# Hybrid GLA/SWA/MoE layer: LayerNorm 1 in two VectorE operations, packed router weights, GLA tiles scaled into buffers of their own

### What is the reference?

```python
z = x @ w_in[i]
...
a = gla_mixer(gq, gk, gv, glr, gr, gla_gate_up[i], gla_gate_b[i], gla_norm_g[i])
b = swa_mixer(sq, sk, sv, swa_sinks[i], rel_table)
...
merged = gate_a * (a @ w_branch_gla[i]) + gate_b * (b @ w_branch_swa[i])
x1 = layer_norm(DEEPNORM_ALPHA * x + merged @ w_out[i], ln1_g[i], ln1_b[i])
y = hier_moe(x1, router_group_w[i], router_group_b[i], router_expert_w[i],
             router_expert_b[i], expert_w_gate[i], expert_w_up[i], expert_w_down[i])
ple = (p[i] @ w_ple[i]) * jax.nn.sigmoid(x1 @ w_ple_gate[i] + ple_gate_b[i])
x = layer_norm(DEEPNORM_ALPHA * x1 + y + ple, ln2_g[i], ln2_b[i])
```

### What was edited?

- **GLA rows.** `finish_a` writes its scaled tile to `a_out` (the room of the `bst` buffers) and no longer over the tile it read; GpSimd issues the next loads of a buffer pair without waiting for the store, and the store after them. VectorE's wait for all stores before the second channel slice is gone.
- **LayerNorm 1.** ScalarE's normalising pass and VectorE's two passes (gain, bias) become two VectorE operations: (y - mean) * gain, then * rstd + bias. ScalarE keeps the square root. A tile's transposes follow one pass later instead of two.
- **Router.** Its weights come early to a tile of their own; ScalarE and VectorE pack their high part in columns 0 to 35 and their low part in columns 64 to 99 of one block, so that half of the tokens takes 16 matmuls (high and low activations by the packed block) instead of 24. The first half stands right after the second slice of `w_out`, the other after the second gate pass. The logits' two parts are added by VectorE. The choice is cut in three and stands after the evacuations of gate passes 2, 3 and 4; `place` moves from pass 2 to pass 4; the embedding's matmuls of pass 0 move behind pass 1.
- **Loads.** The gate's slices, the embedding's weights and the first tiles of `p` are issued during the second slice of `w_out`; a piece of x1 is loaded back after its own store.
- **End.** The order of the last tiles is 6, 0, 7, 1, ... instead of 0, 6, 7, 1, ...; ScalarE takes a square root of one column before them.

```diff
...
-        bst = [take(SL) for _ in range(4)]
+        a_out = [take(D) for _ in range(2)]
+        bst = [v[:, h * SL:(h + 1) * SL] for v in a_out for h in range(2)]
...
-        ORDER = (0, NT - 2, NT - 1) + tuple(range(1, SUMMED))
+        ORDER = (NT - 2, 0, NT - 1) + tuple(range(1, SUMMED))
...
                         sp.dma_start(ln_b, bcast(a["ln1_b"], D)).then_inc(ln_ld, 16)
+                        with nc.allow_non_contiguous_dma(reason="a router's few columns"):
+                            sp.dma_start(rt_raw[:, :, 0:NG], a["router_group_w"][0].rearrange("(k p) n -> p k n", p=P)
+                                         ).then_inc(ln_ld, 16)
+                            for g in range(NG):
+                                sp.dma_start(rt_raw[:, :, NG + EPG * g:NG + EPG * (g + 1)],
+                                             a["router_expert_w"][0, g].rearrange("(k p) n -> p k n", p=P)
+                                             ).then_inc(ln_ld, 16)
+                    if (i, t) == (1, 1):
+                        load_slice(S_PG, cols(a["w_ple_gate"][0], 0))
+                    if (i, t) == (1, 3):
+                        load_slice(S_PG + 1, cols(a["w_ple_gate"][0], SL))
+                    if (i, t) == (1, NT - 3):
+
+                        sp.wait_ge(x1_ready[0], 2)
+                        sp.wait_ge(x1_ready[1], 2)
+                        sp.dma_start(wple, a["w_ple"][0].rearrange("(k p) n -> p k n", p=P)).then_inc(pw_ld, 16)
+                        sp.dma_start(pg_bc, bcast(a["ple_gate_b"], D)).then_inc(pw_ld, 16)
+                        for u in range(2):
+                            load_p(u)
...
                 pool.wait_ge(a_ok[j], t // 2 + 1)
-                pool.dma_start(a_d[t * P:(t + 1) * P, :], fin_o[j]).then_inc(a_st[j], 16)
                 if t + 2 < NT:
                     pool.dma_start(fin_r[j], r_d[(t + 2) * P:(t + 3) * P, :]).then_inc(o_ld[j], 16)
-                    pool.wait_ge(a_st[j], 16 * (t // 2 + 1))
                     pool.dma_start(fin_o[j], o_d[(t + 2) * P:(t + 3) * P, :]).then_inc(o_ld[j], 16)
+                pool.dma_start(a_d[t * P:(t + 1) * P, :], a_out[j]).then_inc(a_st[j], 16)
...
-            slice_tokens(S_WO + 1, B_WO + NT // 2, after=lambda t: transpose_x1(t - 2) if t > 1 else None)
-            transpose_x1(NT - 2)
-
-            to_channels(S_RT, 0, 0, B_RT, True, False)
+
+            def router_logits(h):
+
+                pe.wait_ge(tp_lo, TL_M + NT * (h + 1))
+                for k in range(KC):
+                    for x in acts:
+                        ins = pe.matmul(bank(6 + h), blk_h[:, k, :], x[:, k, h * SL:(h + 1) * SL],
+                                        start=k == 0 and x is act_h, stop=k == KC - 1 and x is act_l)
+                ins.then_inc(rt_mm, 1)
+            slice_tokens(S_WO + 1, B_WO + NT // 2, after=lambda t: transpose_x1(t - 1) if t else None)
+            pe.wait_ge(rt_lo, 2)
+            router_logits(0)
             transpose_x1(NT - 1)
-            pe.wait_ge(tp_lo, TL_X1)
-            to_channels(S_RT, 0, 1, B_RT, False, True)
-            for b in range(2):
-                pe.wait_ge(pj_free[b], B_PG + 1)
-            for t in range(NT):
-                ins = pe.transpose(bank(2 + t // 4)[:, (t % 4) * P:(t % 4 + 1) * P], lgT[:, t * P:(t + 1) * P], ident)
-            ins.then_inc(lg_tp, 1)
...
+            def embed(i, t):
+
+                if i == 0:
+                    pe.wait_ge(p_ev, t + 1)
+                pe.wait_ge(pp_free[t % 2], i * (NT // 2) + t // 2 + 1)
+                for k in range(PKC):
+                    ins = pe.matmul(bank(4 + t % 2), pT[:, k, t * P:(t + 1) * P],
+                                    wple[:, k, i * SL:(i + 1) * SL], start=k == 0, stop=k == PKC - 1)
+                ins.then_inc(pp_done[t % 2], 1)
...
+                        router_logits(1)
+                        embed(0, 0)
+                        embed(0, 1)
+                        pe.wait_ge(rt_hi, 3)
+                        for u in range(NT):
+                            ins = pe.transpose(bank(6 + u // 4)[:, (u % 4) * P:(u % 4 + 1) * P],
+                                               lgT[:, u * P:(u + 1) * P], ident)
+                        ins.then_inc(lg_tp, 1)
+                        transpose_p(2)
+                    else:
+                        embed(i, t)
...
+            act.wait_ge(ln_ld, 16 * (4 + NG))
+            func(blk_h[:, 0:KC, :], cst[:, None, K_ONE:K_ONE + P].to_broadcast([P, KC, P])).then_inc(act_own, 1)
+            act.wait_ge(act_own, own.done())
+            func(blk_h[:, 0:KC, 0:NLOG], rt_raw).then_inc(rt_hi, 1)
+
+            for t in range(NT):
                 if t == NT - 1:
-                    split(S_RT, B_WO + NT - 1, NLOG)
-                if t < NT:
-                    act.wait_ge(ln_v, t + 1)
-                    func(rstd[:, t:t + 1], rstd[:, t:t + 1], ACT.Sqrt).then_inc(ln_s, 1)
-                    act.wait_ge(ln_r, t + 1)
-                    if t > 1:
-                        act.wait_ge(x1_ready[t % 2], t // 2)
-                    func(xn[t % 2], y_n[:, t, :], ACT.Identity, bias=nmr[:, t:t + 1], scale=rstd[:, t:t + 1]
-                         ).then_inc(xn_ok, 1)
-                if t > 1:
+                    split(S_PG, B_WO + NT - 1)
+                act.wait_ge(ln_v, t + 1)
+                func(rstd[:, t:t + 1], rstd[:, t:t + 1], ACT.Sqrt).then_inc(ln_s, 1)
+                if t:
                     for h in range(2):
-                        tile_high(t - 2, h, 4 * NT + 2 * (t - 2) + h + 5)
-
+                        tile_high(t - 1, h, 4 * NT + 2 * (t - 1) + h + 5)
+
+            def logits_out(h):
+                act.wait_ge(rt_mm, h + 1)
+                func(lgT[:, h * SL:(h + 1) * SL], bank(6 + h)).then_inc(rt_hi, 1)
+            logits_out(0)
...
+                        act.wait_ge(x1_ready[1], NT // 2)
+                        evac_p(0)
+                        evac_p(1)
+                        logits_out(1)
+                        evac_p(2)
+                    if i == 0 and 0 < t and t + 2 < NT:
                         evac_p(t + 2)
+                    if (i, t) == (0, 3):
+                        act.wait_ge(r_mx, 1)
+                        func(g_e, g_e, ACT.Exp).then_inc(r_ex, 1)
+                        act.wait_ge(r_dif, 1)
+                        func(e_mx[1], e_mx[1], ACT.Exp).then_inc(r_e2, 1)
...
+            func(f_sd[:, 0:1], f_eps, ACT.Sqrt).then_inc(act_own, 1)
+            act.wait_ge(act_own, own.done())
...
                 if t == 0:
                     dve.wait_ge(gu_ld, 48)
+                    dve.wait_ge(tp_lo, TL_B)
+                if t > 1:
+                    dve.wait_ge(a_st[j], 16 * (t // 2))
                 for h in range(GH):
                     cut = slice(h * GV, (h + 1) * GV)
-                    dve.scalar_tensor_tensor(fin_o[j][:, cut], fin_o[j][:, cut], ssq[:, t, h:h + 1], fin_r[j][:, cut],
+                    dve.scalar_tensor_tensor(a_out[j][:, cut], fin_o[j][:, cut], ssq[:, t, h:h + 1], fin_r[j][:, cut],
                                              ALU.mult, ALU.mult).then_inc(dve_own, 1)
                     dve.wait_ge(dve_own, own.done())
-                dve.tensor_tensor(fin_o[j], fin_o[j], ng_bc, ALU.mult).then_inc(a_ok[j], 1)
+                dve.tensor_tensor(a_out[j], a_out[j], ng_bc, ALU.mult).then_inc(a_ok[j], 1)
...
-                if (i, h, c) == (1, 0, 0):
-                    for b in range(2):
-                        dve.wait_ge(a_st[b], 16 * (NT // 2))
                 gated(mT[:, i * CPS + c, h * SL:(h + 1) * SL], 0, B_WS, j, m)
                 if (i, h) == (0, 0) and c < 2:
                     for q in range(2 * c + 12, 2 * c + 14):
                         b_low(q)
                 if i == 0 and 4 * h + c:
                     finish_a(4 * h + c - 1)
-                if i == 0 and 4 * h + c == NT - 1:
+                if (i, h, c) == (1, 0, 0):
                     finish_a(NT - 1)
...
-            def gain_x1(t):
-                j = t % 2
-                dve.wait_ge(xn_ok, t + 1)
-                dve.tensor_tensor(xn[j], xn[j], ln_g, ALU.mult).then_inc(dve_own, 1)
+            def x1_low(t):
...
+            def mixed(i, t):
+                j, n = t % 2, i * (NT // 2) + t // 2
+                piece = y_n[:, t, i * SL:(i + 1) * SL]
+                dve.wait_ge(xp_ld[j], 16 * (n + 1))
+                dve.wait_ge(pj_done[j], B_WO + n + 1)
+                dve.scalar_tensor_tensor(piece, xpc[j], ALPHA, bank(j), ALU.mult, ALU.add).then_inc(pj_free[j], 1)
+                dve.wait_ge(pj_free[j], B_WO + n + 2)
+                dve.bn_stats(stats[:, t, i, :], piece).then_inc(dve_own, 1)
+                dve.wait_ge(dve_own, own.done())
+
+            def normalised(t):
+                j, c = t % 2, slice(t, t + 1)
+                dve.bn_aggr(mv[:, t, :], stats[:, t].rearrange("p i s -> p (i s)")).then_inc(dve_own, 1)
+                dve.wait_ge(dve_own, own.done())
```

(116 more changed lines are left out.)

165 lines of the change are left out of this document (60 added, 105 removed).

### Where does the old version spend its time?

How to read it: one execution, slowest core, us unless ns; L and a number is a source line. 1 busy time by engine, 2 the same in 40 slices (tenths; PEclk the granted TensorE clock), 3 DMA queues, 4 the chain that set the end, 5 groups by cost and what they waited for, 6 DMA issues and landing times.

```text
span 1856.2 us, 28073 instructions
## 1 busy us (share of the span) xinstructions
PE 1768.6 (95%) x8542; PEld 1430.3 (77%) x8542; DVE 1046.9 (56%) x1294; ACT 867.1 (47%) x1123; POOL 243.3 (13%) x346
## 2 busy tenths in 40 slices
PE   7999999999999999959999889989999999999985
PEld 6888888888888777748887666768888888888862
DVE  3114555541111243653453755289999999999946
ACT  3132322321223555413231331078888888888834
POOL 0011222211100000110000004022112111121100
PEclk9999999999999999989999999999999999999997
DMA  6242323331234324673323442679999999999747
GB/s 253 97 122 100 122 76 121 121 119 63 90 116 148 115 100 154 233 270 102 108 74 120 145 150 68 221 293 426 394 386 386 390 386 391 391 385 388 301 163 275
DMA packets 116684, 388.34 MB, mean 209 GB/s; under 512 B 23826, under 2 KB 31250, under 8 KB 92051
## 3 DMA queue, kind: packets, MB, share of 16 engines
q1 hardware_dynamic: 90466, 315.26, 45.8%
q0 software_dynamic: 26160, 72.31, 10.8%
HBM read 335.21 MB, written 69.14 MB: 218 GB/s over the span
## 4 chain that ended last, share of the span: by engine, by line
PE 85%; DMA 5%; DVE 5%; ACT 2%; issue 2%; another core or an unknown queue 1%; SPq 0%; DVEq 0%; ACTq 0%; POOL 0%; POOLq 0%
PE ps L888 45%; PE ps L1184 18%; PE ps L1207 9%; PE ps L1052 2%; PE ps L987 2%; DMA a_n<-arena 2%; PE ps L1140 1%; PE ps L1014 1%; PE ps L1065 1%; PE ps L1158 1%; DMA arena<-o_n 1%; PE ps L939 1%; DMA y_n<-arena 1%; PE ps L1194 1%; PE ps L1003 1%
## 5 line engine op out<-in xcount | busy, mean ns | idle before, releaser
L1272 ACT ACTIVATE act_h<-arena 128x1024 fp32r (+2 forms) x292 | 293.0, 1014 | 77.2 <-PE ps L1207 39.0
L888 PE MATMUL ps<-act_h,wgt_h 128*128 128x512 f32 x768 | 305.2, 397 | 23.0 <-DVE wgt_l L1642 11.1
L2034 DVE TENSOR_TENSOR act_l<-arena,act_h 128x1024 fp32r<-128x1024 f32 x256 | 307.3, 1221 | 15.2 <-ACT act_h L1272 7.6
L888 PE MATMUL ps<-act_l,wgt_h 128*128 128x512 f32 x768 | 301.1, 392 | 0.0
L888 PE MATMUL ps<-act_h,wgt_l 128*128 128x512 f32 x768 | 301.0, 392 | 0.0
L1272 ACT ACTIVATE arena<-ps 128x512 f32<-128x512 f32 (+5 forms) x245 | 143.2, 602 | 331.4 <-PE ps L888 271.0
L1272 ACT ACTIVATE wgt_h<-arena 128x1024 fp32r (+3 forms) x220 | 222.1, 1035 | 88.6 <-PE ps L888 72.4
L1642 DVE TENSOR_TENSOR wgt_l<-arena,wgt_h 128x1024 fp32r<-128x1024 f32 (+2 forms) x92 | 102.5, 1144 | 276.8 <-ACT wgt_h L1272 272.6
L888 PE MATMUL ps<-wgt_h,act_h 128*128 128x512 f32 (+1 forms) x640 | 250.1, 391 | 4.9 <-DVE wgt_l L1642 4.9
L1272 ACT ACTIVATE arena<-arena 128x512 f32<-128x512 f32 (+4 forms) x131 | 74.9, 585 | 368.8 <-DVE arena L1687 121.3
L888 PE MATMUL ps<-wgt_h,act_l 128*128 128x512 f32 (+1 forms) x640 | 244.1, 381 | 0.0
(11 more groups left out here) (184 smaller groups left out, 2483.5 us busy)
## 6 DMA issues: line engine op xcount, KB each, us to landing
arena<-in_expert_w_gate SPq DMA_DIRECT2D x64, 1024.0 KB
arena<-in_expert_w_up SPq DMA_DIRECT2D x64, 1024.0 KB
arena<-in_expert_w_down SPq DMA_DIRECT2D x64, 1024.0 KB
arena<-in_w_in SPq DMA_DIRECT2D x12, 2048.0 KB, 9.9
z_t<-arena POOLq DMA_DIRECT2D x56, 256.0 KB, 2.3
arena<-z_t SPq DMA_DIRECT2D x40, 256.0 KB, 3.2
arena<-y_n SPq DMA_DIRECT2D x16, 512.0 KB, 8.0
kv_n<-arena POOLq DMA_DIRECT2D x24, 256.0 KB, 2.3
```

Source lines behind the costliest of these rows:

```text
L888: ins = pe.matmul(out, left(x, k), right(y, k), start=k == 0 and (x, y) == (0, 0), stop=k == KC - 1 and x == 1)
L1272: return act.activation(out, in_, f, **kw)
L2034: dve.tensor_tensor(dst[:, w * c:w * (c + 1), :], arrived(src, m, b, slice(w * c, w * (c + 1))), f(high[:, w * c:w * (c + 1), :]), ALU.sub ...
```

### What were the times without the change?

| what | value |
|---|---|
| time, median of 3 runs | 1855.03 us (1854.14 to 1856.03) |
| the profiled execution: time | 1857.94 us |
| the profiled execution: span | 1856.2 us |
| TensorE matmul busy | 1768.6 us (95%) |
| VectorE busy | 1046.9 us (56%) |
| ScalarE busy | 867.1 us (47%) |
| GpSimd busy | 243.3 us (13%) |
| granted TensorE clock, mean | 0.983 |

### What happened to the run time?

Faster: a run takes 2.3% less time than it did.

The changed kernel takes 1811.97 us (median of 4 runs, 1808.81 to 1814.43) against 1855.1 us before (4 runs). The ratio is 0.9767, 95% interval 0.9749 to 0.9784: 43.2 us less (1855.1 x 0.0233), with 40.1 to 46.6 us in the interval. The profiled execution's span fell by 49.5 us, from 1856.2 to 1806.7 us; the timed runs are the measure, and the trace tells where its own 49.5 us come from.

The account below looks back on a forecast made before the run. The prediction took TensorE (busy 95% of the span) to bound the kernel. Its terms summed as 1855.0 - 16 - 20 - 1.5 + 4 - 1.3, near 1820; it said 1821 us, range 1810 to 1836.

Parts of the forecast that it names:

- The GLA rows: GLA rows: output buffers of their own take four store latencies off the chain, low parts 1 to 4 us late; gain 16 us.
- LayerNorm's loop: Loop with LayerNorm: the shorter chain per tile gives perhaps 1.5 us more.
- From the last output pass to the second gate pass: There, half of the router covers most of the last tile's LayerNorm, the rest returns about 8 us; gain 20 us.
- The placement: Gate passes: the choice delays VectorE, which starts the placement late, so the eighth pass waits; loss about 4 us.
- The end: Near the kernel's end: ScalarE's table load of 1.28 us moves off the chain; gain about 1.3 us.
- The rival, a late placement that holds the experts up to 1862 us: Spread choice delays placement, slot naming and first gather; experts start over 35 us later, about 1862 us; chance of slower 0.03.

### Why was the prediction right, and where its terms were off?

Forecast were 1821 us and a range of 1810 to 1836; measured were 1811.97 us. The direction and the main mechanism were right: TensorE bounds the kernel, and the change pays mostly by what it takes out of TensorE's waits (35.1 us less idle time of the 49.5 us that the trace lost). The single terms were less right than the range: term by term the trace brought 48.0 us where 34.8 were forecast, one term had the wrong sign, one was in part credited to the wrong cause, and that the GLA rows brought the forecast size is luck, since the wait was counted wrongly.

The main cause of the 43.2 us is that TensorE no longer waits between the second output slice and the gate's passes. The stretch that ends with the third gate pass lost 25.8 of the trace's 49.5 us; 17.1 went up to the end of the stage with the GLA rows, 3.3 between the third gate pass and the last down projection and 3.2 at the end. Behind the last output pass TensorE was busy 33.86 of 49 us before, and is busy 25.78 of 26 us now. Three single undos account for 20.3 to 23.1 of the 25.8 us by their traces: LayerNorm 1 put back into ScalarE's and VectorE's hands 12.2 us (timed: 14.3), the router and its choice put back in front of the gate's passes 5.0 to 7.8 (timed, with the placement put back too: 11.5), 24 router matmuls instead of 16 3.1 (timed: 5.0). The timed ones are uncertain by 4 to 5 us. The early loads and the new order of the end were not undone by themselves.

- **The GLA rows, forecast 16 us: right in size, not in the counting.** The trace lost 17.1 us up to the end of that stage, 1.6 of them before the GLA's output had even ended (759.09 and 757.53 us), so 15.6 belong to it. The forecast counted four store latencies out of the chain and the next slice's low parts 1 to 4 us late. They still come 6.8 us late, because the stores did not leave the chain: VectorE now waits 11.3 us for stores that must free its two output buffers, where it waited 19.3 us for loads before. What made up for it is that the 8.5 us of waits on the gated product vanished altogether and that TensorE's mean granted clock in 80 us of this stage rose from 0.92 to 0.96. With the GLA rows changed alone in the kernel before, the time fell by 12.2 us (9.1 to 15.2); that trace gained 13.7 us at the place and lost 3.5 again later. Since seven traces with these rows reach the end of that stage anywhere from 875.83 to 881.01 us, a difference between 13.7 and 17.1 us shows nothing.
- **LayerNorm's loop, forecast 1.5 us: right for the loop, but its worth lay behind the loop.** Up to the end of the last output pass the trace gained 1.3 us. But before, LayerNorm went round a ring of VectorE and ScalarE in 7.49 us a tile, where a pass and the transposes of a tile take TensorE 6.34 us, and so it fell behind; the debt came due as a wait of 6.98 us behind the loop. The forecast gave that stretch to the router half. With LayerNorm put back, the lag of two passes with it, and the router half where the change puts it, the kernel took 14.3 us more, and the stretch from the last output pass to the third gate pass took 37.1 us instead of 25.8 (50.4 in the kernel before). With the two operations kept and only the transposes put back to two passes behind, the tiles stayed 6.33 us apart and the cost was 1.3 us, within the uncertainty. So the form of LayerNorm counted and not the lag of the transposes; by the chain of the ring it is ScalarE's pass of 1.24 us, without which the ring would take an estimated 6.25 us.
- **From the last output pass to the second gate pass, forecast 20 us: right in kind, in part for another reason.** The trace gained 24.6 us from the end of the last output pass to the third gate pass. That half of the router covers most of the last tile's LayerNorm came true as counted (it ends at 1045.49 us, that tile's transposes start at 1045.58), and the other half and the embedding follow without a listed wait. But it only covers a LayerNorm that is on time: with LayerNorm as before, waits of 2.74 and 3.76 us stood behind the same router half. So 11.3 of the 24.6 us need the shorter LayerNorm, which the forecast had at 1.5 us.
- **The placement, forecast 4 us of loss: wrong.** The step that failed is "VectorE starts it late, and the eighth pass should wait about 4 us". The placement began 3.3 us after the start of the evacuation ahead of it, as it did before (3.2 us): the three parts of the choice (5.3, 4.1 and 1.0 us of VectorE) fitted into passes in which VectorE otherwise waits 3.8 to 5.3 us for TensorE. The evacuation behind the placement ended at 1104.28, just before the eighth pass began at 1104.53. Had TensorE only run the two passes in between, of 5.5 us each, the eighth would have been ready 3.4 us before its bank (an estimate from the start of the sixth at 1089.92); the embedding's matmuls between the passes, 1.72 us each, filled that time. Instead of a loss there was a gain of 3.3 us up to the last down projection, 2.1 to 3.3 in the four traces with this order. Before, VectorE stood still for 10.54 us ahead of the seventh pass's evacuation, the second gate slice's low parts came late, and TensorE waited 2.1 us for them. Such a gap is in each of the three traces with the placement at the third pass (10.5 to 10.6 us); in the other five no gap of this kind is longer than 5 us. Moving the placement alone from the third to the fifth pass saved 3.8 us there in the trace, while the timed difference (2.6 us) is within the uncertainty.
- **The end, forecast 1.3 us: 3.2 us in the trace, uncertain.** ScalarE's table load of 1.28 us did leave the chain: it now stands at 1754.22 us, where ScalarE has nothing else to do, and lasts 1.28 us there as well. The Trainium skill (ScalarE: Activation LUTs, What ACT_TABLE_LOAD costs) gives about 1283 ns for the load; the trace agrees. The forecast did not count the new order of the tiles: the first tile finished is now one that VectorE sums itself, so the chain goes from the landed rows straight to VectorE and no longer through TensorE's routing matmuls (6.77 us before). From the end of the last store of expert rows to the first operation of the final LayerNorm it is 13.9 us instead of 18.1. This was read from the traces and not run by itself; six traces with the changed end scatter over 2.9 us (68.08 to 70.98 us), two with the old one stand at 71.70 and 73.12.
- **The rival, a late placement that holds the experts up to 1862 us, did not come.** The experts' first up projection in the chain started 46.4 us earlier (1190.65 instead of 1237.04 us).

The chain of the end, of the kernel after:

```profile
1764.84 7.20 DMA arena<-y_n
1772.13 1.29 DVE arena L2156
1773.45 2.50 DVE arena L2156 x3
```

Open is what VectorE waited for in the gap. The profile puts it down to "remote", that is to nothing it can name. In the three traces with the long gap, VectorE resumes 3.0 to 3.1 us after GpSimd's last slot-naming DMA is issued (1149.11 and 1152.12 us in the kernel before); that is a coincidence in time and no proof. A rival is the supply of instructions: in each of the three gaps the DMA list shows one packet on an instruction queue (the kernel after has one in these passes too, without a gap), and no run tests it. Open is also how the single changes add up: 12.2, 14.3, 11.5 and 5.0 us come to 43.0 us, but with 3 to 5 us of uncertainty in each, and without the early loads and the end, that is no check.

### What carries over to other kernels?

Read the pace of a loop by the distance of one engine's recurring instruction, and compare it with that engine's own work in a turn: waits of 0.92 us listed for TensorE hid a ring that was 1.15 us a tile too slow and a wait of some 7 us behind the loop. A lag between two engines in a loop hides such a ring until the loop ends, so the cost shows up where the ring is over. Where two engines pass a tile back and forth, taking one engine's step out of the ring can pay in full on a third engine: here eight passes of 1.24 us on ScalarE, which was busy 47% of the span, went with 14.3 us of TensorE's time (12.2 in the trace). Side work of an otherwise idle engine is best cut into pieces about as long as its idle time in one turn of the bounding engine, as the choice was here. And a second buffer for outputs takes the store out of the way of the next load, but with only two of them the store still holds up the tile after next: count that wait.

### What did the runs show of the hardware that was not expected?

- A short idle time of TensorE can cost twice, but the same idle time does not always do so. With the GLA rows changed alone, TensorE waited 2.27 us ahead of the second output slice; the stretch behind it had a mean granted clock of 0.91, and 72 matmuls took 18.20 us, where they took 16.61 us in the kernel before, behind a wait of 1.23 us. But with the router in front the wait at the same place was 2.31 us, and with the transposes two passes behind 2.92 us, and both were followed by the full clock. The length of one wait thus does not tell what clock follows. The two levels are 1.2 and 2.4 GHz. The Trainium skill (TensorE: Matmul & The Clock Gate, Part 1: The HAM clock gate) says that only these two levels are granted; means such as 0.91 over a stretch are in keeping with that.
- Two kernels with the same code up to the third gate pass differed between the first two marks by 2.8 us in their traces, of which 1.6 us by a router half that took 5.55 us in the one and 3.98 us in the other, and 1.3 us by the wait for the second output slice (2.31 and 1.04 us). Seven kernels with the same GLA rows differed by up to 5.2 us at the mark behind them. Differences of that size between two traces should not be read as effects.
- VectorE can stand still for 10.5 us without a wait that the profile can name, at the same operation in three kernels.

The stretches behind the waits of 2.31 and 2.92 us, in that order (stretch, us; busy time of each engine; granted clock, DMA share, GB/s):

```profile
993.60:1012.00 18.40, 18.36 (x89) 15.42 (x90) 15.55 (x24) 5.45 (x9) 1.07 (x2) 1.00 0.70 238
```

```profile
993.00:1011.40 18.40, 18.38 (x85) 15.36 (x86) 15.22 (x23) 4.45 (x7) 1.07 (x2) 1.00 0.69 240
```
